# A transformer layer streamed through a weight ring: which engine issues the transfers that wait for a result

**Profiler page.** How to read it: one execution, slowest core, us unless ns; L and a number is a source line. 1 busy time by engine, 2 the same in 40 slices (tenths; PEclk the granted TensorE clock), 3 DMA queues, 4 the chain that set the end, 5 groups by cost and what they waited for, 6 DMA issues and landing times.

```text
span 433.7 us, 6267 instructions; the slowest of 8 cores (426.4 to 433.7 us)
## 1 busy us (share of the span) xinstructions
PE 405.6 (94%) x2631; PEld 334.3 (77%) x2631; DVE 285.8 (66%) x398; ACT 153.1 (35%) x195; POOL 30.0 (7%) x47
## 2 busy tenths in 40 slices
PE   4997999999999999999999999999987987999992
PEld 2997996999989978999976679999654644565551
DVE  2001030399369979997976966516999777889785
ACT  3000130620010460034535630005656656676660
POOL 0000089100000000000000000000025000000000
PEclk9999899999999999999999999999999999999997
DMA  7999999999999999792799999999999999999910
GB/s 197 327 321 342 338 304 335 340 343 341 341 346 335 308 346 327 216 311 79 212 328 337 348 339 348 270 341 334 326 228 351 334 295 345 342 349 338 342 72 30
DMA packets 20740, 130.18 MB, mean 300 GB/s; under 512 B 2197, under 2 KB 3382, under 8 KB 5960
## 3 DMA queue, kind: packets, MB, share of 16 engines
q1 hardware_dynamic: 20712, 129.78, 91.4%
HBM read 128.90 MB, written 0.87 MB: 299 GB/s over the span
## 4 chain that ended last, share of the span: by engine, by line
PE 56%; DMA 25%; DVE 8%; SPq 5%; ACT 3%; issue 2%; DVEq 0%; ACTq 0%
PE psum L476 26%; PE psum L454 12%; DMA xt<-in_x_tok 5%; DMA ring<-in_w_ffn_in 5%; DMA ring<-in_w_ffn_out 5%; PE psum L641 5%; PE psum L643 5%; PE psum L642 5%; DMA g_dram<-g_sb 5%; DMA ring<-in_w_o 4%; SPq L391 2%; DVE ring_lo L1220 2%; PE psum L523 2%; SPq L380 1%; ACT w_hi L889 1%
## 5 line engine op out<-in xcount | busy, mean ns | idle before, releaser
L1220 DVE TENSOR_TENSOR ring_lo<-ring,w_hi 128x2048 fp32r<-128x2048 f32 (+1 forms) x40 | 88.2, 2217 | 27.0 <-ACT w_hi L889 26.4
L889 ACT ACTIVATE w_hi<-ring 128x2048 fp32r<-128x2048 f32 (+1 forms) x40 | 71.2, 1788 | 61.4 <-DMA ring<-in_w_ffn_in 23.9
L476 PE MATMUL psum<-ho,ring 128*128 128x112 f32 (+1 forms) x640 | 72.5, 275 | 0.1
L476 PEld LDWEIGHTS psum<-ho,ring 128*128 128x128 f32 x640 | 72.0, 192 | 0.4 <-DMA ring<-in_w_o 0.3
L1011 DVE SCALAR_TENSOR_TENSOR modj<-ring,crow 128x1024 f32<-128x1024 f32 x32 | 39.0, 1220 | 8.1 <-DMA ring<-in_w_mod 8.0
L1011 DVE SCALAR_TENSOR_TENSOR ring<-ring,crow 128x1024 f32<-128x1024 f32 x32 | 39.0, 1220 | 0.0
L641 PE MATMUL psum<-w_hi,h_hi 128*80 128x512 f32 x88 | 35.2, 400 | 2.3 <-DVE ring_lo L1220 2.3
L643 PE MATMUL psum<-w_hi,h_lo 128*80 128x512 f32 x88 | 34.7, 394 | 0.0
L642 PE MATMUL psum<-ring_lo,h_hi 128*80 128x512 f32 x88 | 34.6, 393 | 0.0
L476 PEld LDWEIGHTS psum<-csil,ring 128*128 128x128 f32 x256 | 30.2, 200 | 4.6 <-issue 4.6
L476 PE MATMUL psum<-csil,ring 128*128 128x112 f32 x256 | 30.4, 284 | 3.1 <-DMA ring<-in_w_mod 3.1
(11 more groups left out here) (229 smaller groups left out, 606.9 us busy)
## 6 DMA issues: line engine op xcount, KB each, us to landing
ring<-in_w_mod SPq DMA_DIRECT2D x24, 1024.0 KB, 17.0
ring<-in_w_ffn_in SPq DMA_DIRECT2D x22, 1024.0 KB, 23.3
ring<-in_w_ffn_out SPq DMA_DIRECT2D x11, 1024.0 KB, 22.5
ring<-in_w_o SPq DMA_DIRECT2D x8, 1024.0 KB, 20.7
ring<-in_w_wv SPq DMA_DIRECT2D x8, 1024.0 KB, 10.0
ring<-in_w_wa SPq DMA_DIRECT2D x8, 1024.0 KB, 12.5
ring<-in_w_q SPq DMA_DIRECT2D x4, 1024.0 KB, 23.8
ring<-in_w_wkT SPq DMA_DIRECT2D x4, 1024.0 KB, 16.6
```

Of the source, the lines that this page charges most:

```text
L476: ins = mm(out[:, 0:x.shape[1]], w, x, start=n == 0, stop=n == len(pairs) - 1)
L889: A(w_hi[n % NS][:, cols], ring[:, u % RING, cols], ACT.Copy).then_inc(hi_ok, 1)
L1220: V.tensor_tensor(ring_lo[:, slot, cols], ring[:, slot, cols], w_hi[n % NS][:, cols].bitcast(F32), ALU.subtract).then_inc(lo_ok, 1)
```

**Timings so far.**

| | before |
|---|---|
| time, median of 3 runs | 441.02 us (439.86 to 441.24) |
| span of the slowest core in the profiled execution | 433.7 us |
| spans of the 8 cores | 426.4 to 433.7 us |
| PE busy | 405.6 us (94%) |
| DVE busy | 285.8 us (66%) |
| ACT busy | 153.1 us (35%) |
| POOL busy | 30.0 us (7%) |
| moved by DMA | 130.18 MB, mean 300 GB/s |

**Computes.**

```python
sh1, sc1, g1, sh2, sc2, g2 = jnp.split(mod, 6, axis=-1)
h = x * (1 + sc1) + sh1
out, finals = mixer(h, l, p, init, fourier_fn)      # mLSTM + Fourier branches, gates, w_out
x = layer_norm(ALPHA * x + g1 * out, p['ln_gain'][l, 0], p['ln_bias'][l, 0])
h2 = x * (1 + sc2) + sh2
a, u = jnp.split(h2 @ p['w_ffn_in'][l], 2, axis=-1)
f = (jax.nn.silu(a) * u) @ p['w_ffn_out'][l]
x = layer_norm(ALPHA * x + g2 * f, p['ln_gain'][l, 1], p['ln_bias'][l, 1])
```

**Modification.** GpSimd issues the transfers that wait for a result, in a new order, ahead of its work on `z_row`. SyncE issues only loads, and the two parts of the output at the end, which have a semaphore of their own.

```diff
-            load_units(UNIT["o", 7], UNIT["wa", 4])
-            gate_to_dram(g1_dram, g1_sb, g1_sb_ok, g1_stored)
-            load_units(UNIT["wa", 4], UNIT["wa", 7])
-            sp.wait_ge(unit_done, USED[MIXED[-1]])
-            gate_rows(g1_row, g1_dram, g1_stored, g1_in)
-            sp.dma_start(x_row[:], x_rows).then_inc(x_in, 16)
-            load_units(UNIT["wa", 7], first_ffn + 4)
-
-            sp.wait_ge(mg_ok, 2)
-            sp.dma_start(ln1_row[:], ln_rows[0:2].unsqueeze(0).broadcast_to([T, 2, D])).then_inc(ln1_in, 16)
-
-            sp.wait_ge(unit_done, USED["wb", 0])
-            sp.dma_start(ln_row[:], ln_rows[2:4].unsqueeze(0).broadcast_to([T, 2, D])).then_inc(ln_in, 16)
-            load_units(first_ffn + 4, first_ffn + 10)
-
-            gate_to_dram(g2_dram, g2_sb, g2_sb_ok, g2_stored)
-            sp.wait_ge(st_read, 3)
-            sp.dma_start(new_C, c_out[:]).then_inc(stored, 16)
-            sp.dma_start(new_n, n_out[0:1, :]).then_inc(stored, 16)
-            sp.dma_start(new_m, m_out[0:1, :]).then_inc(stored, 16)
-            load_units(first_ffn + 10, first_ffn + 14)
-            sp.wait_ge(stat1_ok, 1)
-            gate_rows(g2_row, g2_dram, g2_stored, g2_in)
-            load_units(first_ffn + 14, len(STREAM))
+            load_units(UNIT["o", 7], len(STREAM))
...
+            def gate_to_dram(gate_dram, gate_sb, sb_ok, gate_stored):
+                pool.wait_ge(sb_ok, 1)
+                pool.dma_start(gate_dram.rearrange("g k p -> (g k) p"), gate_sb[:]).then_inc(gate_stored, 16)
+
+            def gate_rows(gate_row, gate_dram, gate_stored, gate_in):
+
+                pool.wait_ge(gate_stored, 16)
+                for g in range(2):
+                    pool.dma_start(gate_row[own[g], :], gate_dram[g].rearrange("k p -> (k p)").unsqueeze(0).broadcast_to(
+                        [(TL, TC)[g], D])).then_inc(gate_in, 16)
+
+            pool.wait_ge(unit_done, USED["wb", 0])
+            pool.dma_start(ln_row[:], ln_rows[2:4].unsqueeze(0).broadcast_to([T, 2, D])).then_inc(ln_in, 16)
+            pool.wait_ge(unit_done, USED[MIXED[-1]])
+            pool.dma_start(x_row[:], x_rows).then_inc(x_in, 16)
+            gate_to_dram(g1_dram, g1_sb, g1_sb_ok, g1_stored)
+            gate_rows(g1_row, g1_dram, g1_stored, g1_in)
+            pool.wait_ge(mg_ok, 2)
+            pool.dma_start(ln1_row[:], ln_rows[0:2].unsqueeze(0).broadcast_to([T, 2, D])).then_inc(ln1_in, 16)
+            gate_to_dram(g2_dram, g2_sb, g2_sb_ok, g2_stored)
+            pool.wait_ge(stat1_ok, 1)
+            gate_rows(g2_row, g2_dram, g2_stored, g2_in)
+            pool.wait_ge(st_read, 3)
+            pool.dma_start(new_C, c_out[:]).then_inc(stored, 16)
+            pool.dma_start(new_n, n_out[0:1, :]).then_inc(stored, 16)
+            pool.dma_start(new_m, m_out[0:1, :]).then_inc(stored, 16)
```

More of the change, by code:

```diff
@@ L318, in build @@
             sem(n) for n in ("smalls_in", "tables_in", "xT_in", "xo_in", "crow_in"))
-        c_done = sem("c_done")
+        c_done, y_stored = sem("c_done"), sem("y_stored")
         pad_ok, crow_ok, mod2_used, scratch_ok = (sem(n) for n in ("pad_ok", "crow_ok", "mod2_used", "scratch_ok"))
@@ L433, in _ @@
-            sp.wait_ge(stat1_ok, 1)
-            gate_rows(g2_row, g2_dram, g2_stored, g2_in)
-            load_units(first_ffn + 14, len(STREAM))
+            load_units(UNIT["o", 7], len(STREAM))
             for half in range(2):
                 sp.wait_ge(y_ok, half + 1)
-                sp.dma_start(y_out[:, half * HALF:(half + 1) * HALF], y_row[:, half * HALF:(half + 1) * HALF]).then_inc(stored, 16)
-            sp.wait_ge(stored, 16 * 5)
+                sp.dma_start(y_out[:, half * HALF:(half + 1) * HALF], y_row[:, half * HALF:(half + 1) * HALF]).then_inc(y_stored, 16)
@@ L441, in _ @@
+            sp.wait_ge(y_stored, 32)
+            sp.wait_ge(stored, 48)
         @block.tensor
```

**Forecast.** The prediction took weight loads on full DMA engines from about 257 us on as the bound; 441.0 less 4.1 us for ln_row's move gave 436.9 us, and it predicted 437.0 us, range 433.5 to 441.5.

**After the run.** The edit saved 1.2% of the run time.

| | before | after |
|---|---|---|
| first chip: time, median | 441.02 us (439.86 to 441.47) | 435.44 us |
| first chip: ratio to before | | 0.9877 (95%: 0.9844 to 0.9911) |
| second chip: time, median | 441.95 us (439.83 to 443.85) | 434.75 us |
| second chip: ratio to before | | 0.985 (95%: 0.9816 to 0.9885) |
| profiled execution: longest span | 433.7 us | 432.5 us |

The change made the kernel 5.4 us faster on the first chip (3.9 to 6.9) and 6.6 us on the second (5.1 to 8.1); each is the ratio times 441 or 442 us.

The account below looks back on a forecast made before the run.

Parts of the forecast that it names:

- The main cause: Issuing ln_row (640 KB) near 175 us, where there is room, instead of at 303.2 us takes 4.1 us off the bound stretch.
- Its price: ln_row and ln1_row cost 8.2 us of DMA time, bytes and lost rate at 303 to 325 us; half, 4.1 us, leaves.
- The bound: From about 257 us on, weight loads set the end: DMA engines 99 to 101% busy, ScalarE waiting 23.9 us for ffn_in units.
- The room in TensorE's multiplications: 33 units from 320.5 us at 12 x 235 ns could end at 413.6 us; they ended at 425.7 us before.
- SyncE's waits are mostly no loss: Waits taken from SyncE, longest 12.5 us for g2's way to DRAM, gain mostly nothing, as DMA engines stayed 99% busy.
- The step that failed: The sum credited only ln_row's move, 4.1 us, and gave no gain to moving the other transfers from SyncE to GpSimd.
- The sum: For the whole kernel: 441.0 us before, less 4.1 us for the early row, gives 436.9 us.
- a queue of GpSimd's own that cuts in ahead of due weights: GpSimd's transfers delay units awaited at 303 to 320 us, giving about 443 us; strongest opposing case, with slower given 0.12.

**Why the prediction was right, and the term it left too small.**

**The main cause holds.** The prediction said that the gain is not in SyncE's waits but in one transfer: ln_row, 640 KB of broadcast rows, issued at 303 us in a stretch where the DMA engines are full, goes to about 178 us, where they are not. With that move alone, and every transfer still issued by SyncE, the kernel took 438.4 us against 442.39 us; by the ratio it is 1.1% less (0.75 to 1.44%), or 4.9 us (3.3 to 6.4). Taken back alone from the changed kernel, on one chip, it cost 4.3 us (439.06 against 434.75 us; 3.4 us by the ratios). So the early row is the larger part of the measured gain of 5.4 to 6.6 us.

**Its price was about right.** The prediction had 4.1 us for the move of the one row: 1.9 us for its bytes and 2.2 us because the pair, ln_row and its twin ln1_row, landed at 224 GB/s on the slowest core while the engines read 101% busy. The averages over the eight cores come near it. From 303 to 325 us the kernel before moves 283 GB/s (290 in another trace of it) and the kernel with the early row 318, which is (318 - 283) / 341 x 22 = 2.3 us (1.8 with the 290), and the bytes are 0.66 MB / 341 GB/s = 1.9 us: 3.7 to 4.2 us. The 341 GB/s are what the kernel before moves right behind that stretch.

**The bound was right.** After the change the DMA engines are still 97 to 103% busy in nearly every stretch from 257 to 412 us (95% in 336 to 347 us). ScalarE's wait for ffn_in units between 301 and 428 us fell from 12.7 and 18.7 us (mean of the cores, two traces of before) to 5.6 and 5.9 us (two of after). The room in TensorE's multiplications, which by the prediction could have ended at 413.6 us, was not used up: the last one ended at 424.4 us. It is the cores that wait for loads that set the time. With the early row issued by SyncE, four cores waited 0.9 us or less for ffn_in units and had spans of 428.5 to 430.7 us; the other four waited 9.5 to 14.9 us and had 433.4 to 436.5.

**That SyncE's waits are mostly no loss: supported.** With only the store of each gate to DRAM and its reading back given to GpSimd, SyncE no longer waits 12.5 us for g2's way to DRAM, and the ratio was 0.9972 (0.994 to 1.0005): 1.2 us, and perhaps nothing. The other direction agrees: the early row gave its 4.9 us while SyncE still waited 9.6, 8.9 and 7.7 us for the gates and 7.5 us for mg_lo, a result of VectorE.

**The step that failed is the size of the rest.** The sum, 441.0 - 4.1 = 436.9 us, gave nothing to the rest of the change. With everything moved to GpSimd except that the row stayed late, the kernel was 0.73% faster than before (0.46 to 1.0%), which is 3.2 us, and 0.94% faster on another chip. The prediction had expected harm, if anything, from a queue of GpSimd's own that cuts in ahead of due weights (about 443 us); what was measured is a gain. The pair of layer-norm rows alone given to GpSimd, at the same points of the computation, made the kernel 0.37% faster (0.14 to 0.59%), 1.6 us (0.6 to 2.6). The rows then landed in 11.8 and 16.0 us and not in 21.7 and 24.0, and the cores moved 308 GB/s and not 283 to 290 from 303 to 325 us: (308 - 283) / 341 x 22 = 1.6 us, or 1.2 with the 290, most or all of it. For the other transfers the rates point the same way. From 257 to 303 us, the stretch of x_row (the core's own rows of x) and of g1's way to DRAM and back, the cores moved 325 GB/s when SyncE issued these and 332 when GpSimd did: (332 - 325) / 341 x 46 = 0.9 us. These 0.9 us are an estimate from rates, as x_row and the state outputs were not tried alone, and the rest of the 3.2 us is not settled. Nor is the reason shown. At a DMA share of 1.00 the engines are not starved in either case, so what SyncE's freed waits save is not idle time of theirs; but with GpSimd as issuer the loads also go out earlier relative to the rows (SyncE's wait of 5.2 to 8.1 us for mg_lo is gone), and that was not taken apart from the queue.

**Do the two parts add up?** The early row (4.9 us, 3.3 to 6.4) and the rest (3.2 us, 2.0 to 4.4) come to 8.1 us, and the change gave 6.6 (5.1 to 8.1). The difference is not clear of the noise. The rates would explain it: with GpSimd as issuer a late row lowers the rate less, so there is less to save by moving it. From 303 to 325 us the cores fall short of 341 GB/s by what would take 3.7 us with two late rows by SyncE and 2.0 by GpSimd; with one late row it is 1.5 and 1.1. With its bytes the early row would be worth 2.8 us under GpSimd's issue, where 3.4 to 4.3 were measured.

**How the pages read beside this.** g2's store landed 20.1 us after its issue by SyncE, behind the ring loads that SyncE had issued; GpSimd waited only 6.1 us for it in the changed kernel, with the DMA engines 97% busy. The Trainium skill, "DMA: Bandwidth & Descriptors", section "Queues, rings and completion order", states that each DMA engine goes round-robin between the queues that have work, a packet at a time; by that rule a small transfer on a second queue need not wait for the loads, and the trace agrees. The same page, section "Issuing engines are not separate DMA queues", has it that starting transfers from several engines saves only the time to start them, usually small. Here the pair given to GpSimd alone gained 1.6 us and raised the rate by 18 to 25 GB/s from 303 to 325 us, with the DMA engines busy throughout; the measurement decides.

**What to carry to other kernels.**

When the DMA engines are full to the end, look for transfers in that stretch that need no late result, and move them to one with room. Price them by the rate that their stretch loses and not by their bytes alone: 1.31 MB of broadcast rows cost about 7 to 7.5 us here (3.8 us of bytes and 3.3 to 3.7 us of lost rate) and not 3.8. A long wait in the queue of the engine that issues loads need not be a loss: here one of 12.5 us, through which the DMA share stayed at 0.99 or more, was worth 1.2 us at the most likely and 2.7 at most. Where such rows must stay late, it is worth trying them on GpSimd's queue. And average over the cores before trusting a rate: the slowest core alone showed 75 GB/s between one late row and two, the mean of the eight 36.

**What the runs showed of the hardware that was not expected.**

- The same two broadcast rows (80 x 2048 each, f32) went with a rate of 283 to 290 GB/s on the mean of the cores from 303 to 325 us when SyncE issued them among its loads, and of 308 GB/s when GpSimd did, at a share of 1.00 both times. Why was not tried.
- Of what the pair costs by GpSimd, its own packets show only a part: they took 4.8 us of all 16 engines, 1.0 us more than 1.31 MB at 341 GB/s, while the stretch from 303 to 325 us fell short of 341 GB/s by what would take 2.1 us. The rest is in the loads beside them.
- x_row and g1's trip to DRAM and back went with 324 to 326 GB/s from 257 to 303 us, mean of the cores, by SyncE (four traces) and with 332 by GpSimd (four traces), both at a share of 1.00.
- Issue by GpSimd was not slow beside a busy VectorE: 0.53 us for ln1_row at 307.6 us, in a stretch where VectorE was busy 10.56 of 11 us.
- The span of one execution can mislead: the first trace of the kernel before had a longest span of 433.7 us, the second 440.1 us. Their rates differ less (290 and 283 GB/s in 303 to 325 us, mean of the cores).
